# A sixth weight slot for the experts of a two-layer mixture-of-experts trunk, kept in the rows of the modulation

## The chip, the cores and the metric

The kernel runs on one core of a Trainium2 chip. What counts is the device time of one execution in microseconds, as the median over several runs. Its engines are TensorE (PE, whose weight loads the profile lists as PEld), VectorE (DVE), ScalarE (ACT), GpSimd (POOL) and SyncE (SP). SP computes nothing here: it issues the transfers of the weights from main memory, in order, and waits on semaphores ahead of them. Transfers are moved by 16 DMA engines.

## The reference, cut to what matters

Two layers. Each has a modulation, a mixer (Fourier, attention, recurrence), an output projection, and then a mixture of 64 experts of which every token takes 8:

```python
D_MODEL, DEPTH, N_EXPERTS, TOP_K, D_EXPERT = 1024, 2, 64, 8, 128      # 128 + 256 = 384 tokens
def _moe(h, p):
    ...                                             # sigmoid router, groups, the best 8 of 64
    hg = jnp.einsum('td,edf->tef', h, p['w_gate'])
    hu = jnp.einsum('td,edf->tef', h, p['w_up'])
    act = jax.nn.silu(hg) * hu * gates[:, :, None]
    routed = jnp.einsum('tef,efd->td', act, p['w_down'])
    shared = (jax.nn.silu(h @ p['ws_gate']) * (h @ p['ws_up'])) @ p['ws_down']
    return routed + shared
```

All is 32-bit. One expert has three matrices (gate, up, down) of 512 KB each, 1.5 MB in all (1.573 million bytes); the 64 experts of a layer are 100.7 million bytes.

## The kernel before, in words

After the router is done, VectorE and TensorE make a table: the experts sorted by how many tokens they have, and which rows of tokens each takes. The expert stage then runs 56 units, numbered 0 to 55, in a fixed order of kinds, seven to a turn, eight turns. A unit has 128 rows in two halves of 64. A "whole" unit is one large expert over both halves. A "single" unit is one expert on the first half; its second half is for the overflow of some larger expert (a "spare" load, whose transfer is left out when there is no overflow). A "pair" unit is two small experts, one on each half. So a turn takes eight experts' own weights, and 64 own loads ("own" 0 to 63) serve 56 units. How many tokens an expert has comes out of the router, so no weight can be requested before the table names the experts.

For each unit, GpSimd gathers its token rows from main memory with an indirect transfer (line 767), TensorE turns them (line 1171), multiplies them with gate and up in 32 instructions (line 1184), turns the result, and multiplies it with down in 8 instructions (line 1201). GpSimd scatters the result rows to main memory (line 774). In TensorE's order, unit n is: turn the rows of n+1, turn the activations of n-1, gate and up of n, down of n-1. The first matmul of line 1184 waits until gate and up of all its loads are there (`up_loaded`), the first of line 1201 until down is there (`down_loaded`). Gate and up of a slot count on one semaphore (`own_up_in`), 16 counts each, and TensorE waits for all 32; down counts on another.

Own weights live in slots of 12 KB in each of the 128 partitions (3 KB numbers: gate, up and down side by side). There are five: four in `slab` and one in `h_hi_slot`, both memory that the mixer has left by then. Spare loads have two slots in `ring`. Own load i goes into slot i mod 5. The transfers stand on SP in one order, a sorted list: first gate and up of the first five own and two spare loads, then their downs, all of which wait only for the table; then, for every later load, gate and up after the matmuls of line 1184 of the unit that used the slot last (bank `GU`, `bank2_full` below), and down after the matmuls of line 1201 of that unit (bank `Yb`, `bank5_full`). `load_part` reads the expert's number (line 662) and issues the transfers (line 668 for own, 670 for spare).

`mod_rows` holds rows of the modulation as they come from PSUM: [128, 2, 1024], 8 KB per partition. ScalarE writes them (`rows_of_modulation`) and TensorE turns them (line 846, `modT0` to `modT5`), the last of a layer ahead of the expert stage.

Of the kernel before, what the change touches and what calls it, by code (L numbers as in the profile page):

```python
# [22 lines left out]
P = 128  # L23
# [16 lines left out]
NXW = SINGLE  # L40
EMPTY = 65536
NOBODY = 255
OWN_SLOTS = 5
XBUF = 5


# [103 lines left out]

def trunk_program(nc, T, CF, CM, y_prompt, y_sample, new_k, new_v, new_state):
    DEPTH, _, _, DH, VD = T["cache_k"].shape[1], 0, 0, T["cache_k"].shape[3], T["cache_k"].shape[4]
    D = T["x_prompt"].shape[2]
    NJ = D // P
# [19 lines left out]
    with ctx:  # L174
        def sb(name, shape, dt=F32):
            return ctx.enter_context(nc.sbuf_tensor(name, shape, dt))

        def sem(name):
            return ctx.enter_context(nc.semaphore(name))
# [26 lines left out]
        slab_slots = [slab[:, i * 3 * D:(i + 1) * 3 * D] for i in range(4)]  # L206
# [3 lines left out]
        h_hi_slot = nc.alloc_sbuf_tensor_at("h_hi_slot", [P, 3 * D], F32, offset=h_hi_at)  # L210
# [36 lines left out]
        scond = sb("scond", [P, NJ, 2])  # L247
        mod = sb("mod", [P, 6, NJ, 2])
        gain = sb("gain", [P, NJ, 2])
        mod_rows = sb("mod_rows", [P, 2, D])  # L250
        scond_wide = sb("scond_wide", [P, NJ, GROUP])

        b_ada = sb("b_ada", [P, 6, NJ])
# [113 lines left out]
        def const(name):  # L367
# [8 lines left out]
        banks = Banks([ctx.enter_context(nc.psum_tensor(f"bank{b}", [P, 512], F32)) for b in range(8)],  # L376
                      [sem(f"bank{b}_full") for b in range(8)], [sem(f"bank{b}_empty") for b in range(8)], DEPTH)
# [54 lines left out]
        shared_in = sem("shared_in")  # L432
        own_up_in = [sem(f"own{s}_up_in") for s in range(OWN_SLOTS)]
        own_down_in = [sem(f"own{s}_down_in") for s in range(OWN_SLOTS)]
        spare_up_in = [sem(f"spare{s}_up_in") for s in range(NSLOT)]
# [114 lines left out]
        def slot_uses(kind, s):  # L550
            n, slots = (len(own_loads), OWN_SLOTS) if kind == "own" else (len(spare_loads), NSLOT)
            return sum(1 for i in range(n) if i % slots == s)
# [3 lines left out]
        def load_slot(kind, i):  # L556

            if kind == "own":
                s = i % OWN_SLOTS
                return (slab_slots[s] if s < 4 else h_hi_slot[:, :]), own_up_in[s], own_down_in[s], i // OWN_SLOTS  # L560
            s = i % NSLOT
            return ring[:, s, 0:3 * D], spare_up_in[s], spare_down_in[s], i // NSLOT

        def up_loaded(eng, l, kind, i):
            _, up_in, _, turn = load_slot(kind, i)
            eng.wait_ge(up_in, 32 * (l * slot_uses(kind, i % (OWN_SLOTS if kind == "own" else NSLOT)) + turn + 1))

        def down_loaded(eng, l, kind, i):
            _, _, down_in, turn = load_slot(kind, i)
            eng.wait_ge(down_in, 16 * (l * slot_uses(kind, i % (OWN_SLOTS if kind == "own" else NSLOT)) + turn + 1))  # L570

        def expert_slot(n, half):
            return load_slot(*loads_of_unit[n][half])[0]
# [42 lines left out]
        def slot_released(sp, l, b):  # L616

            prev = b - NSLOT
            if prev < 0:
                sp.wait_ge(slots_idle.sem, slots_idle.at(l, 0))  # L620
            elif prev in split_blocks:
                sp.wait_ge(w_lo_ready.sem, w_lo_ready.at(l, 2 * split_blocks.index(prev) + 2))
            elif prev in last_fill:
                banks.read(sp, *last_fill[prev])
            else:
                sp.wait_ge(slot_read, l * READS + sum(1 for k in range(prev + 1) if k not in last_fill and k not in split_blocks))
# [9 lines left out]
        @block.sync  # L636
        def _(sp):
            sp.dma_start(rows[:, 0, :], T["x_prompt"][0]).then_inc(consts_in, 16)
            sp.dma_start(rows[:, 1:3, :], T["x_sample"][0].rearrange("(i p) d -> p i d", p=P)).then_inc(consts_in, 16)
            sp.dma_start(consts[:, :], CF).then_inc(consts_in, 16)  # L640
            sp.dma_start(masks_f, CM.rearrange("m p t -> p m t")).then_inc(consts_in, 16)
            sp.dma_start(cond[:, 0, :], T["c_ctx"].rearrange("(p j) -> p j", j=NJ)).then_inc(consts_in, 16)
            sp.dma_start(cond[:, 1, :], T["c"][0].rearrange("(p j) -> p j", j=NJ)).then_inc(consts_in, 16)
            sp.dma_start(lb_all[:, :, :], T["lower_bounds"].rearrange("l d w -> l (d w)").partition_broadcast(P))\
              .then_inc(consts_in, 16)
            for l in range(DEPTH):
                banks.enter("layer", l)
                for b, (_, parts) in enumerate(fixed):
                    slot_released(sp, l, b)
                    for j, n, at, src in parts:  # L650
                        dst = ring[:, b % NSLOT, at:at + j * n].rearrange("p (j n) -> p j n", j=j)
                        sp.dma_start(dst, src(l)).then_inc(slot_full[b % NSLOT], 16)

                sources = (w_gate_all, w_up_all, w_down_all)
                expert = {}

                def load_part(kind, i, parts):

                    dst, up_in, down_in, _ = load_slot(kind, i)
                    w = own_loads[i][1] if kind == "own" else spare_loads[i][1]  # L660
                    if (kind, i) not in expert:
                        expert[kind, i] = sp.value_load(owner_i[0:1, w:w + 1], min_val=0, max_val=E - 1 if kind == "own" else NOBODY)
                    e = expert[kind, i]
                    for k in parts:
                        to = dst[:, k * D:(k + 1) * D]
                        full = down_in if k == 2 else up_in
                        if kind == "own":
                            sp.dma_start(to, sources[k][bass.ds(e + l * E, 1)].rearrange("o p n -> (o p) n")).then_inc(full, 16)
                        else:
                            sp.dma_start(to, sources[k][bass.ds((e & (E - 1)) + l * E, 1)].rearrange("o p n -> (o p) n"),  # L670
                                         cond=e < E).then_inc(full, 16)
                    if 2 in parts:
                        del expert[kind, i]

                banks.read(sp, "hgT", 1)
                sp.wait_ge(results_out, 48 * (l + 1))
                banks.wait_emptied(sp, "owner")
                steps = []
                for kind, loads, slots in (("own", own_loads, OWN_SLOTS), ("spare", spare_loads, NSLOT)):
                    for i, (n, w) in enumerate(loads):  # L680
                        if i < slots:
                            steps.append((-2, 2 * n + (kind == "spare"), kind, i, (0, 1), None))
                            steps.append((-1, 2 * n + (kind == "spare"), kind, i, (2,), None))
                        else:
                            m = loads[i - slots][0]
                            steps.append((2 * m, 2 * n, kind, i, (0, 1), m))
                            steps.append((2 * m + 3, 2 * n, kind, i, (2,), m))
                steps.sort(key=lambda x: x[:2])
                for _, _, kind, i, parts, m in steps:
                    if m is None:  # L690
                        if kind == "spare" and 0 in parts:
                            slot_released(sp, l, NFIX + i)
                    elif 0 in parts:
                        banks.read(sp, "GU", 0, m)
                    else:
                        banks.read(sp, "Yb", 0, m)
                    load_part(kind, i, parts)
            banks.enter("final")
            sp.wait_ge(x_ready.sem, x_ready.at(DEPTH, 0))
            sp.dma_start(final_g, T["final_g"].partition_broadcast(P)).then_inc(final_g_in, 16)  # L700
            for i in range(2):
                banks.wait_emptied(sp, "rows", i)
            sp.dma_start(y_prompt[0], rows[:, 0, :]).then_inc(y_out, 16)
            for i in range(2, 2 * NTILE):
                banks.wait_emptied(sp, "rows", i)
            sp.dma_start(y_sample[0].rearrange("(i p) d -> p i d", p=P), rows[:, 1:3, :]).then_inc(y_out, 16)
            sp.wait_ge(y_out, 32)
            sp.wait_ge(results_out, 48 * DEPTH)
# [1281 lines left out]
```

## Time and profile before

| what | value |
|---|---|
| median of 3 runs (lowest, highest) | 1668.26 us (1668.23, 1669.83) |
| the profiled execution: its own time, its span | 1670.65 us, 1668.2 us |
| PE busy | 1389.0 us, 83% of the span |
| DVE, ACT, POOL busy | 669.1, 407.8, 256.3 us |
| bytes moved by DMA | 386.83 MB, 232 GB/s on the mean |
| expert stage of layer 0, of layer 1 | about 413 to 786 us, 1229 to 1601 us of the span |

Times in the rows are microseconds from the first instruction. The DMA share is the mean busy share of the 16 DMA engines (a little over 1 can occur), so 0.75 means that on the mean 12 of them moved something. The time "to landing" of a transfer is from its issue to the last of its 16 counts on its semaphore.

### The profile page before, as it was taken

The numbers are of one execution on the slowest core, as the hardware profiler recorded it, in microseconds if no ns is written. First come the engines' busy times: TensorE is split into PE (matmuls) and PEld (weight loads), VectorE is DVE, ScalarE is ACT, GpSimd is POOL, SyncE is SP. The second block draws the span as 40 slices with busy tenths as digits, with TensorE's granted clock in tenths as the row PEclk, the third lists the DMA queues.
The fourth block names the chain that finished last, engine by engine and source line by source line (L and its number), as shares of the span: only waits on it lengthen the run. The fifth ranks groups of instructions, "written<-read, shape, count | busy, mean of one in ns | idle before, by whom it ended". The sixth has DMA issues, their size and how long they took to land.

```text
span 1668.2 us, 23905 instructions
## 1 busy us (share of the span) xinstructions
PE 1389.0 (83%) x8772; PEld 948.1 (57%) x8772; DVE 669.1 (40%) x1374; ACT 407.8 (24%) x788; POOL 256.3 (15%) x273
## 2 busy tenths in 40 slices
PE   4799687986999999997058996778879999999942
PEld 2598474964555555554028974667655555555521
DVE  4432668144333222222743347653614222222246
ACT  2223515121222222221013344231112222222201
POOL 2000000001232323221010000000023322323200
PEclk9799857977999999999578997699889999999975
DMA  9543202227899989994875322122299999999853
GB/s 320 214 167 143 107 4 103 87 88 286 327 357 342 345 320 335 334 325 174 364 247 192 113 102 101 41 102 101 98 379 358 358 344 339 336 327 322 304 219 149
DMA packets 128259, 386.83 MB, mean 232 GB/s; under 512 B 28464, under 2 KB 33392, under 8 KB 124944
## 3 DMA queue, kind: packets, MB, share of 16 engines
q1 hardware_dynamic: 89136, 299.18, 49.5%
q0 software_dynamic: 35552, 60.97, 10.1%
q10 hardware_dynamic: 3456, 25.17, 3.6%
q8 instruction: 71, 1.16, 0.3%
q14 instruction: 44, 0.36, 0.1%
HBM read 496.08 MB, written 64.75 MB: 336 GB/s over the span
## 4 chain that ended last, share of the span: by engine, by line
PE 64%; DVE 16%; DMA 13%; issue 2%; ACT 2%; SPq 1%; DVEq 0%; POOL 0%; POOLq 0%; ACTq 0%
PE bank L1184 21%; PE bank L1201 10%; PE bank L1171 6%; PE bank L1092 5%; PE bank L813 4%; PE bank L814 4%; PE bank L815 4%; DVE aT L1882 4%; DMA ring<-in_w_ada 3%; DMA h_hi_slot<-in_w_up 3%; DMA slab<-in_w_up 3%; DVE aT L1623 1%; DMA slab<-in_w_down 1%; PE bank L1108 1%; DMA ring<-in_w_in 1%
## 5 line engine op out<-in xcount | busy, mean ns | idle before, releaser
L1184 PE MATMUL bank<-slab,xT 128*64 128x256 f32 x1888 | 357.2, 386 | 12.3 <-issue 11.0
L1184 PEld LDWEIGHTS bank<-slab,xT 128*64 128x64 f32 x1888 | 209.4, 138 | 121.2 <-issue 28.9
L1184 PE MATMUL bank<-ring,xT 128*64 128x256 f32 x1184 | 273.1, 384 | 0.0
L774 POOL DMA_INDIRECT sums_scratch<-h,row_table x112 | 112.8, 1007 | 506.4 <-PE bank L1171 411.6
L1201 PE MATMUL bank<-slab,work 128*64 128x512 f32 x472 | 180.8, 593 | 2.9 <-DVE work L1871 1.9
L1865 DVE TENSOR_TENSOR work<-work,bank 128x128 f32<-128x128 f32 x112 | 32.2, 288 | 363.4 <-ACT work L1448 363.4
L1184 PEld LDWEIGHTS bank<-ring,xT 128*64 128x64 f32 x1184 | 156.9, 137 | 0.0
L1201 PE MATMUL bank<-ring,work 128*64 128x512 f32 x296 | 139.4, 593 | 0.0
L1448 ACT ACTIVATE work<-bank 128x128 f32<-128x128 f32 x112 | 31.1, 278 | 421.7 <-PE bank L1184 421.7
L1854 DVE COPY h<-bank 128x512 f32<-128x512 f32 x112 | 77.5, 692 | 129.3 <-PE bank L1201 129.3
L1535 DVE TENSOR_TENSOR w_lo<-ring,w_hi 128x2048 fp32r<-128x2048 f32 x24 | 55.0, 2292 | 121.3 <-ACT w_hi L1272 121.3
L1171 PEld LDWEIGHTS bank<-consts,big 128*128 128x128 f32 x544 | 61.1, 145 | 72.0 <-issue 51.1
L1848 DVE COPY xT<-bank 128x512 f32<-128x512 f32 x112 | 77.5, 692 | 58.6 <-PE bank L1171 58.4
L1435 ACT ACTIVATE xT<-bank 128x512 f32<-128x512 f32 x112 | 67.0, 598 | 118.7 <-PE bank L1171 118.7
L1171 PE MATMUL bank<-consts,big 128*128 128x128 f32 x544 | 77.8, 288 | 19.9 <-DMA big<-rows_scratch,token_table 19.9
L1184 PE MATMUL bank<-h_hi_slot,xT 128*64 128x256 f32 x512 | 89.7, 386 | 2.9 <-issue 2.4
L1201 PEld LDWEIGHTS bank<-slab,work 128*64 128x64 f32 x472 | 52.7, 137 | 69.0 <-issue 54.2
L1222 PE MATMUL bank<-consts,aT 128*128 128x128 f32 x48 | 11.8, 426 | 88.6 <-DVEq L1885 88.6
L1092 PE MATMUL bank<-big,ring 128*128 128x384 f32 x256 | 84.8, 487 | 0.0
L1441 ACT ACTIVATE h<-bank 128x512 f32<-128x512 f32 x112 | 66.9, 597 | 70.8 <-PE bank L1201 70.8
L767 POOL DMA_INDIRECT big<-rows_scratch,token_table x68 | 69.1, 1017 | 88.4 <-DVE token_table L1838 60.0
L1092 PEld LDWEIGHTS bank<-big,ring 128*128 128x128 f32 x256 | 80.1, 314 | 3.7 <-DVE mod L1507 0.2
(330 smaller groups left out, 2293.6 us busy)
## 6 DMA issues: line engine op xcount, KB each, us to landing
slab<-in_w_gate SPq DMA_DIRECT2D x104, 512.0 KB, 5.4
slab<-in_w_up SPq DMA_DIRECT2D x104, 512.0 KB, 19.0
slab<-in_w_down SPq DMA_DIRECT2D x104, 512.0 KB, 20.5
ring<-in_w_ada SPq DMA_DIRECT2D x24, 2048.0 KB, 8.7
ring<-in_w_gate SPq DMA_DIRECT2D x74, 512.0 KB
ring<-in_w_up SPq DMA_DIRECT2D x74, 512.0 KB
ring<-in_w_down SPq DMA_DIRECT2D x74, 512.0 KB
slab<-sums_scratch ACTq DMA_DIRECT2D x24, 1024.0 KB, 11.7
```

What stands on the lines that cost most here:

```text
L767: pool.indirect_dma_start(x_slots[n % XBUF], None, rows_dram, bass.IndirectOffsetOnAxis(ap=token_table[:, u:u + 1], axis=0), bounds_check= ...
L774: pool.indirect_dma_start(sums_dram, bass.IndirectOffsetOnAxis(ap=row_table[:, u:u + 1], axis=0), y_rows[:, n % 3, :], None, bounds_check= ...
L813: mm(out, a[0], b[0], start=start, stop=False)
L814: mm(out, a[0], b[1], start=False, stop=False)
L1092: last = mm(bk[:, 0:TOK], w[:, c, j:D:NJ], mixT[:, 4 * half + c, :], start=(half == 0 and c == 0), stop=(half == 1 and c == 3))
L1171: last = tr(bk[:, j * P:(j + 1) * P], x_slots[n % XBUF][:, (4 * half + j) * P:(4 * half + j + 1) * P], ident)
L1184: last = mm(bk[r, 0:2 * P].rearrange("p (k f) -> p k f", k=2), xT[:, n % 2, j, r], w[:, j, :, :], start=(j == 0), stop=(j == NJ - 1))
L1201: last = mm(bk[r, :], actT[:, n % 2, r], expert_slot(n, half)[:, 2 * D + c * 512:2 * D + (c + 1) * 512], start=True, stop=True)
L1435: banks.emptied(af(xT[:, n % 2, 0:4, :].rearrange("p j s -> p (j s)"), bk[:, :], ACT.Copy), "XTa")
L1441: banks.emptied(af(y_rows[:, n % 3, 0:512], bk[:, :], ACT.Copy), "Ya")
L1848: banks.emptied(copy(xT[:, n % 2, 4:8, :].rearrange("p j s -> p (j s)"), bk[:, :]), "XTb")
L1854: banks.emptied(copy(y_rows[:, n % 3, 512:1024], bk[:, :]), "Yb")
```

## The change

A sixth own slot is added. `mod_rows` grows from 8 KB to 12 KB per partition, which is the size of a slot, and becomes slot 5; own load i now goes into slot i mod 6, so own load 6 and all later ones have other slots and wait for other units than before. The two groups of transfers of own load 5 (gate and up, then down) move to the front, with those that wait only for the table; ahead of each, SP waits until the last rows of the modulation have been turned (`modT5`). Nothing is removed. TensorE's work and its order stay as they were.

```diff
-OWN_SLOTS = 5
+OWN_SLOTS = 6
...
-        mod_rows = sb("mod_rows", [P, 2, D])
+        mod_rows = sb("mod_rows", [P, 3, D])
...
             if kind == "own":
                 s = i % OWN_SLOTS
-                return (slab_slots[s] if s < 4 else h_hi_slot[:, :]), own_up_in[s], own_down_in[s], i // OWN_SLOTS
+                where = slab_slots[s] if s < 4 else h_hi_slot[:, :] if s == 4 else mod_rows[:, :, :].rearrange("p i d -> p (i d)")
+                return where, own_up_in[s], own_down_in[s], i // OWN_SLOTS
...
                 for _, _, kind, i, parts, m in steps:
                     if m is None:
+                        if (kind, i) == ("own", 5):
+                            banks.read(sp, "modT5", 1)
                         if kind == "spare" and 0 in parts:
```

The lines below line 559 move by one and those below the last edit by three, so line 668 of before is line 669 or, for the spare loads' 670, 671, and TensorE's line 1184 is line 1187.

SP, at the start of the expert stage of layer 0, before: the last of the loads that wait only for the table (own 4 in `h_hi_slot`), the downs, and then the first load that waits for a unit (`bank2_full` is bank GU), own 5 into `slab`.

```order
L662 TENSOR_LOAD owner_i
L662 ISA x2
L668 ISA
L668 DMA h_hi_slot<-in_w_gate 128x1024
L668 DMA h_hi_slot<-in_w_up 128x1024
L668 DMA slab<-in_w_down 128x1024
L670 DMA ring<-in_w_down 128x1024
L668 DMA slab<-in_w_down 128x1024 x2
L670 DMA ring<-in_w_down 128x1024
L668 DMA slab<-in_w_down 128x1024
L668 DMA h_hi_slot<-in_w_down 128x1024
L662 TENSOR_LOAD owner_i [waits bank2_full]
```

The same place with the change (`bank4_full` is the wait for `modT5`):

```order
L669 DMA h_hi_slot<-in_w_up 128x1024
L663 TENSOR_LOAD owner_i [waits bank4_full]
L663 ISA x2
L669 ISA
L669 DMA mod_rows<-in_w_gate 128x1024
L669 DMA mod_rows<-in_w_up 128x1024
L669 DMA slab<-in_w_down 128x1024
L671 DMA ring<-in_w_down 128x1024
L669 DMA slab<-in_w_down 128x1024 x2
L671 DMA ring<-in_w_down 128x1024
L669 DMA slab<-in_w_down 128x1024
L669 DMA h_hi_slot<-in_w_down 128x1024
```

Gate and up of own load 5 now stand ahead of the first downs; its down follows as the last of this group.

TensorE, at the start of unit 4 of layer 0, which uses own load 5, before:

```order
L1171 MATMUL bank<-consts,big 128x128 [waits bank1_empty]
L1171 MATMUL bank<-consts,big 128x128 x3
L1191 MATMUL bank<-consts,work 128x128 [waits bank3_empty,bank2_empty]
L1184 MATMUL bank<-slab,xT 64x256 [waits bank1_empty,bank0_empty,bank2_empty,spare0_up_in,own0_up_in]
L1184 MATMUL bank<-ring,xT 64x256
```

The same place with the change:

```order
L1174 MATMUL bank<-consts,big 128x128 [waits bank1_empty]
L1174 MATMUL bank<-consts,big 128x128 x3
L1194 MATMUL bank<-consts,work 128x128 [waits bank3_empty,bank2_empty]
L1187 MATMUL bank<-mod_rows,xT 64x256 [waits bank1_empty,bank0_empty,bank2_empty,spare0_up_in,own5_up_in]
L1187 MATMUL bank<-ring,xT 64x256
```

The instructions are the same; the weights of unit 4 come from `mod_rows`, and the wait is for slot 5 and no longer for the second filling of slot 0.

## Rows read from the trace of the kernel before

**Rows 1.** Busy time of TensorE, share of the span, instructions.
```profile
PE 1389.0 (83%) x8772; PEld 948.1 (57%) x8772; DVE 669.1 (40%) x1374; ACT 407.8 (24%) x788; POOL 256.3 (15%) x273
```

**Rows 2.** Chain that ended last, expert stages: start, us, what; 32 matmuls a unit.
```profile
418.71 3.60 PE bank L1184 x32
...
547.77 3.63 PE bank L1184 x32
...
616.26 5.33 PE bank L1184 x32
...
758.98 3.67 PE bank L1184 x32
...
771.96 3.60 PE bank L1184 x32
...
1234.60 3.60 PE bank L1184 x32
...
1586.78 3.60 PE bank L1184 x32
```

**Rows 3.** Stretches of layer 0; the last two columns are DMA share and GB/s.
```profile
400.00:420.00 20.00, 10.86 (x71) 7.62 (x73) 2.56 (x5) 2.07 (x4) 6.05 (x6) 0.66 0.96 378
420.00:440.00 20.00, 20.00 (x157) 11.67 (x155) 5.60 (x12) 4.42 (x9) 5.18 (x6) 1.00 0.83 284
440.00:560.00 120.00, 120.00 (x911) 69.41 (x908) 40.24 (x83) 27.40 (x56) 37.60 (x37) 1.00 0.96 355
560.00:760.00 200.00, 191.36 (x1438) 112.48 (x1438) 55.33 (x119) 43.32 (x88) 59.38 (x59) 0.99 0.92 329
```

**Rows 4.** DMA issues from 418 to 425 us: count, size, median us to landing.
```profile
slab<-in_w_gate SPq DMA_DIRECT2D x2, 512.0 KB, 4.2
slab<-in_w_up SPq DMA_DIRECT2D x2, 512.0 KB, 6.1
```

**Rows 5.** DMA issues from 640 to 720 us, the same columns.
```profile
slab<-in_w_gate SPq DMA_DIRECT2D x11, 512.0 KB, 4.8
slab<-in_w_up SPq DMA_DIRECT2D x11, 512.0 KB, 20.5
```

**Rows 6.** Short stretches after the first burst of loads, both layers; DMA share, GB/s last.
```profile
416.00:424.00 8.00, 8.00 (x66) 4.53 (x62) 1.47 (x4) 1.75 (x4) 0.00 (x0) 1.00 0.71 279
424.00:432.00 8.00, 8.00 (x64) 5.01 (x64) 3.02 (x6) 2.07 (x4) 2.02 (x2) 1.00 0.80 272
432.00:440.00 8.00, 8.00 (x67) 4.76 (x65) 2.29 (x6) 1.47 (x3) 3.16 (x4) 1.00 0.91 290
1232.00:1236.00 4.00, 4.00 (x37) 2.69 (x35) 1.18 (x3) 0.88 (x2) 0.00 (x0) 1.00 0.69 253
1236.00:1256.00 20.00, 20.00 (x157) 11.62 (x155) 5.60 (x12) 4.42 (x9) 5.32 (x6) 1.00 1.00 363
```

**Rows 7.** SP's issues around 397 us: start, us, what.
```profile
396.85 0.38 SPq L668 DMA_DIRECT2D h_hi_slot<-in_w_up  x1
397.32 0.38 SPq L668 DMA_DIRECT2D slab<-in_w_down  x1
```

**Rows 8.** DMA issue at 397.3 us (own 0's down), us to landing.
```profile
slab<-in_w_down SPq DMA_DIRECT2D x1, 512.0 KB, 14.3
```

**Rows 9.** DMA issue at 400.3 us (own 4's down), us to landing.
```profile
h_hi_slot<-in_w_down SPq DMA_DIRECT2D x1, 512.0 KB, 22.9
```

**Rows 10.** DMA issue at 1217.4 us (own 4's down, layer 1), us to landing.
```profile
h_hi_slot<-in_w_down SPq DMA_DIRECT2D x1, 512.0 KB, 20.6
```

**Rows 11.** SP's issues of one slot's down: ns of the issue, shortest, median, longest.
```profile
L668 SPq DMA_DIRECT2D h_hi_slot<-in_w_down x24: 343/385/4157, 400.3 to 1554.4; - x24
```

**Rows 12.** Chain at the first unit of layer 0: first gather, first down.
```profile
402.09 8.98 DMA big<-rows_scratch,token_table
...
422.31 1.72 PE bank L1201 x8
```

**Rows 13.** TensorE's turning of the last modulation rows, 360 to 380 us, first and last start.
```profile
L846 PE MATMUL bank<-consts,mod_rows x8: 272/274/276, 368.4 to 369.1; 128*128 128x128 f32 x8
```

## The prediction

> **What bounds the kernel now.** I read the page first. TensorE is busy for 83% of the span [rows 1], so what can be won lies in the stretches in which it waits. The change acts in the two expert stages alone, so I then followed the chain that ended last through them. There the reader sees one steady step. Unit 1 of layer 0 starts its gate and up at 418.71 us and unit 21 at 547.77, and 129.06 us over 20 units are 6.453 us a unit, with TensorE busy throughout. That is TensorE's own pace, and nothing that moves weights can make it shorter. Later the step stretches: unit 31 starts at 616.26 and unit 52 at 758.98, 142.72 us for 21 units, or 6.80 us a unit. Unit 54 starts at 771.96. From unit 1 to unit 54 are 353.25 us, where 53 steps of 6.453 would be 342.0; so 11.2 us are lost in layer 0. In layer 1 the same two units start at 1234.60 and 1586.78, which is 352.18 us, and 10.2 us are lost [rows 2]. Together 21.4 us, and no slot can bring more.
>
> The lost time is waiting for weights, and the question is what makes them late. If there were too few slots, a load would be requested too late and then arrive at its usual speed. If the DMA engines were too slow, it would be requested early and arrive slowly. The stretches and the landings tell these apart. At 418 to 425 us, with five slots, the parts land 4.2 and 6.1 us after their issue [rows 4]. At 640 to 720 us, with the same five slots and the same sizes, the median time for up is 20.5 us [rows 5]. Five slots at one steady pace of units do not make a transfer three times slower; a queue that has grown does. So from some point on the loads are late because the engines are behind, and the slots only set how long the queue may get.
>
> But the DMA share falls while the loads are latest: 0.96 from 440 to 560 us and 0.92 with 329 GB/s from 560 to 760 [rows 3]. So some of the 16 engines have nothing to do while others are behind. Rows 5 show which share of them. Gate and up of a slot are issued one behind the other, are of one size and count on one semaphore. The view gives gate the first 16 of the 32 counts and up the rest. The first half of the counts is there after 4.8 us and the last after 20.5 us [rows 5]. So about half of the engines are through with both parts at once, and the other half is some 16 us behind. A load counts only when its last count is in, so the late half sets the pace: 6.80 us a unit against TensorE's 6.453 [rows 2]. What the late half has more of, the rows do not tell; the gathered and scattered token rows are the candidate, as they need not fall evenly on the engines.
>
> In the Trainium skill, "DMA: Bandwidth & Descriptors", section "The descriptor swizzle", the first 64 partitions of a transfer belong to eight of the engines and the last 64 to the other eight. By that rule the late half would be the one that carries the first half of each unit's rows, which is the filled one in a single unit; no row here names an engine.
>
> **The change, part by part.** *The sixth slot's first filling.* Own load 5 was requested when unit 0 was done with its gate and up; now it is requested behind own 4, at about 397 us [rows 7]. It is the only load for which a queue that is empty now can be filled. All later loads are requested one place earlier too, but into a late half that has a queue already: one place earlier in such a queue is a longer wait in it, not an earlier landing. So the gain is the idle time of the late half between the first burst and the growth of the queue, and no more than the time of one load: 1.573 million bytes at the 378 GB/s of the burst [rows 3], or 4.2 us.
>
> Layer 0: from 416 to 440 us the share is 0.71, 0.80 and 0.91 in three stretches of 8 us [rows 6]. The mean idle time is 2.3 + 1.6 + 0.7 = 4.6 us. Which half had it? Own 4's down, issued at 400.3 us, landed after 22.9 us [rows 9], at 423.2 us. Until then the late half was at work, so the first 2.3 us belong to the other half. Of the 2.3 us behind 424 the late half can have all or nothing; I take about half, 1.1 us. Bounds: 0 and 4.2 us.
>
> Layer 1: the share is 0.69 from 1232 to 1236 us and 1.00 from then on [rows 6], so 1.2 us are idle on the mean. Own 4's down, issued at 1217.4, landed after 20.6 us [rows 10], at 1238.0 us, behind that hole. So the late half had none of it; I take 0.1 us. Bounds: 0 and 1.2 us.
>
> *The rest of the queue.* From then on the late half works without a break in both versions and has the same bytes to move before the last late load is in. That load lands earlier by the time filled above, and by no more. Where the queue is long, even SP is held at the issue: 0.39 us on the median for one slot's down, 4.16 us at the longest [rows 11]. A sixth slot's load would then be held as well. Cost and gain: nothing.
>
> *Three more transfers in the burst.* Gate and up of own 5 go ahead of the first downs. They push own 0's down back by 2 x 524288 bytes at 378 GB/s, 2.8 us. It was issued at 397.32 us [rows 7] and landed after 14.3 us [rows 8], at 411.6 us; TensorE wants it at 422.31 us [rows 12]. The cover is 10.7 us, so this costs nothing; without the cover it would cost 2.8 us a layer.
>
> *The two added waits on SP.* `modT5` is turned by 369.4 us (the last starts at 369.1 and takes 0.27) [rows 13], and SP reaches the wait behind the issue at 396.85 us [rows 7]. It never waits; behind it stand all later loads, so a real wait would hold them all, but there is none. Nothing. TensorE reads the weights of every sixth load from another address of the same memory, with the same instructions. Nothing.
>
> The sum is -1.1 - 0.1 = -1.2 us. The profiled execution took 1670.65 us, 2.39 us more than the median of 1668.26; it would take 1669.45 us, and the median 1667.1 us.
>
> **The rivals.** *The whole hole counts.* If the 16 engines were evenly late, every idle share after the burst would be worth its full time: 4.2 us in layer 0 (the hole of 4.6 holds one load) and 1.2 us in layer 1, 5.4 us, so 1662.9 us. For it: the holes are there [rows 6]. Against it: the holes lie where the last downs of the burst had not landed [rows 9, 10], and half of the counts come 16 us after the others [rows 5].
>
> The Trainium skill, "DMA: Bandwidth & Descriptors", section "Specifications", gives a core about 358 GB/s of main memory, which would make the engines late together and give this rival's time. The trace shows 378 GB/s in the burst and 329 when the loads are latest [rows 3], so this limit is not what holds here.
>
> *Depth is what lacks.* If a load were late because its slot came free too late, one more slot would give each load about 5.6 us more (a unit's 6.453 us times seven units over eight loads), and all waits would go: -21.4 us, 1646.9 us. For it: every later load waits for a unit. Against it: the time to landing grew from 6.1 to 20.5 us with the slots unchanged [rows 4, 5].
>
> *Slower.* The first unit waits for its gathered rows, which land 8.98 us after their issue at 402.09 us [rows 12]. If they queued behind own 5's gate and up, which are now ahead of them, the stage would start 2.8 us later in each layer: 5.6 us, 1673.9 us. It decides as soon as the rows queue behind the weights and not beside them. Against it: own 4's down, issued 1.8 us before the rows, took 22.9 us [rows 9] and they took 8.98, so they pass the weights.
>
> *It does nothing.* If SP were held at the issue in the burst, own 5 would not start earlier: 1668.3 us. The issues there took 0.38 us [rows 7], so this is unlikely, and it hardly differs from my forecast.
>
> **How the numbers follow.** My forecast (only the late half's idle time) has 0.66, and "does nothing" 0.02; both lie within 0.2% of the time before, 3.3 us, which is about what a measurement of this kernel can tell from no change. The whole hole has 0.18 and depth 0.08, both faster; the gathers have 0.06, slower. So faster 0.26, same 0.68, slower 0.06. The range takes in the first rival with its 5.4 us and a little more, 1662.0, and on the other side the highest run shown, 1669.8; what is left out, depth and slower, has 0.14. The forecast's own range is 1664.9 to 1669.8.
>
> **What would show it.** With the change, the DMA share from 416 to 440 us should be near 1 in layer 0, own 5's parts should be issued at about 397 us, and the time to landing should still grow to 20 us or more, with gate at about 5. The step from unit 31 to unit 52 should still be near 6.8 us, and unit 54 should start about 1 us earlier. If that step falls to 6.45 us, the weights were late for want of slots, and I am wrong. If unit 54 of layer 0 starts 4 us earlier, the holes were the late engines' too.

## The result, and the profile after

The changed kernel takes 1658.25 us (median of 4 runs, 1657.02 to 1658.66) where the kernel before takes 1669.05 us in the runs beside it (1668.23 to 1669.88). The ratio is 0.9934, 95% interval 0.9917 to 0.9951: 10.8 us faster. Forecast were 1667.1 us and no measurable change; the range ended at 1662.0. A second series of the same kernel gave 0.9927 [0.9902, 0.9953]. Three of all executions behind this text took 8 to 30% longer at a lower granted clock (one of the kernel before, one each of two kernels below); the ratios leave them out, the medians do not.

TensorE has the same work as before; it only waits less [rows 1]. The page after:

```profile
PE 1385.6 (84%) x8772; PEld 949.0 (57%) x8772; DVE 669.1 (40%) x1374; ACT 407.5 (25%) x788; POOL 255.6 (15%) x273
```

The line numbers of TensorE's three steps of a unit are three higher after, so L1187 is the gate and up. The chain that ended last, read at the same units as in [rows 2] (start, us, what):

```profile
418.00 3.60 PE bank L1187 x32
...
547.07 3.60 PE bank L1187 x32
...
611.61 3.60 PE bank L1187 x32
...
749.12 3.67 PE bank L1187 x32
...
762.10 3.60 PE bank L1187 x32
...
1227.07 3.60 PE bank L1187 x32
...
1574.33 3.60 PE bank L1187 x32
```

Read the differences. Unit 1 to unit 21 of layer 0 take 129.07 us, as before. From unit 31 (611.61) to unit 52 (749.12) are 137.51 us, 6.55 us a unit where it was 6.80. From unit 1 to unit 54 are 344.1 us, so 2.1 us are lost against 53 steps of 6.453, where it was 11.2; in layer 1 347.26 us and 5.3 us, where it was 10.2. Together 14.1 of the 21.4 us of waits are gone.

The stretches after, in the order of [rows 3] and [rows 6] (the last two columns are DMA share and GB/s):

```profile
420.00:440.00 20.00, 20.00 (x157) 11.68 (x155) 5.60 (x12) 4.41 (x9) 5.89 (x6) 1.00 0.93 341
440.00:560.00 120.00, 120.00 (x911) 69.50 (x909) 40.60 (x84) 27.89 (x57) 36.79 (x37) 1.00 0.97 354
560.00:760.00 200.00, 198.07 (x1508) 116.21 (x1510) 57.08 (x123) 44.48 (x92) 60.18 (x60) 1.00 0.92 330
416.00:424.00 8.00, 8.00 (x66) 4.77 (x61) 2.09 (x5) 1.80 (x5) 0.00 (x0) 1.00 1.00 374
424.00:432.00 8.00, 8.00 (x66) 4.77 (x66) 2.82 (x7) 2.02 (x4) 2.64 (x3) 1.00 0.83 297
432.00:440.00 8.00, 8.00 (x67) 4.79 (x65) 1.87 (x4) 1.47 (x3) 3.25 (x4) 1.00 1.00 379
1232.00:1236.00 4.00, 4.00 (x35) 2.71 (x35) 1.58 (x3) 0.77 (x2) 1.70 (x2) 1.00 1.02 394
```

The holes at 416 us and at 1232 us are filled, as expected; the one from 424 to 432 us hardly, 0.83 for 0.80. From 560 to 760 us the share is 0.92 in both kernels, although TensorE works 198.07 us there and not 191.36: in the kernel after, that stretch holds the end of the loads. Up to 740 us, while loads still come in both, the engines do more after. First before, then after:

```profile
560.00:740.00 180.00, 172.69 (x1297) 101.56 (x1297) 49.73 (x107) 38.90 (x79) 53.34 (x53) 0.99 0.92 330
```

```profile
560.00:740.00 180.00, 178.60 (x1361) 104.36 (x1363) 51.48 (x111) 40.07 (x83) 56.21 (x56) 1.00 0.95 338
```

The landings from 640 to 720 us, against [rows 5], and SP's issues of one slot's down, against [rows 11] (ns: shortest, median, longest):

```profile
slab<-in_w_up SPq DMA_DIRECT2D x9, 512.0 KB, 21.5
...
slab<-in_w_gate SPq DMA_DIRECT2D x8, 512.0 KB, 6.8
```

```profile
L669 SPq DMA_DIRECT2D h_hi_slot<-in_w_down x20: 333/903/2385, 404.7 to 1536.5; - x20
```

Up still takes 21.5 us from issue to landing and gate far less. SP is held much more: 0.90 us on the median where it was 0.39. So a single load is served no sooner after its issue; the loads stand in a longer line, part of it ahead of SP's issue, and each has one place more of time before it is wanted.

Not all of the 14.1 us reach the end: the span is 11.9 us shorter (1668.2 to 1656.3). Most of the rest is given back between the stages: from unit 54 of layer 0 to unit 1 of layer 1 are 464.97 us where it was 462.64, 2.3 us more. First the kernel before, then after (busy times, then granted clock, DMA share, GB/s):

```profile
772.00:1229.00 457.00, 335.76 (x1724) 261.42 (x1724) 219.07 (x451) 120.17 (x225) 24.24 (x30) 0.83 0.42 156
```

```profile
762.00:1222.00 460.00, 339.90 (x1729) 265.23 (x1730) 219.75 (x452) 120.34 (x225) 24.20 (x30) 0.80 0.42 155
```

The two stretches are cut at whole microseconds; by the units' starts, from unit 54 to unit 0 of layer 1, they are 457.1 and 459.5 us. The mean granted clock is 0.80 there instead of 0.83. In the traces of all kernels here this stretch takes 456.7 to 461.9 us, the balanced ones at the upper end, so 2.3 us in one pair of traces is little to go by. Why the clock differs was not tried.

### The profile page after: what moved, and what is told of

It reads as the page before. It is cut to its first block, busy times and chain, and to the rows that moved or that the text cites. A ratio compares the mean times of both kernels' runs of the same rounds, so it can differ in the third digit from the quotient of the medians.

```text
span 1656.3 us, 23905 instructions
## 1 busy us (share of the span) xinstructions
PE 1385.6 (84%) x8772; PEld 949.0 (57%) x8772; DVE 669.1 (40%) x1374; ACT 407.5 (25%) x788; POOL 255.6 (15%) x273
## 3 DMA queue, kind: packets, MB, share of 16 engines
q0 software_dynamic: 35552, 60.97, 10.2%
## 4 chain that ended last, share of the span: by engine, by line
PE 72%; DVE 16%; DMA 7%; issue 2%; ACT 2%; SPq 0%; DVEq 0%; POOL 0%; POOLq 0%; ACTq 0%
PE bank L1187 25%; PE bank L1204 12%; PE bank L1174 7%; PE bank L1095 5%; PE bank L816 4%; PE bank L817 4%; PE bank L818 4%; DVE aT L1885 4%; DMA ring<-in_w_ada 3%; DVE aT L1626 1%; PE bank L1111 1%; DMA ring<-in_w_in 1%; PE bank L835 1%; DMA big<-rows_scratch,token_table 1%; PE bank L1021 1%
## 5 line engine op out<-in xcount | busy, mean ns | idle before, releaser
L1187 PE MATMUL bank<-slab,xT 128*64 128x256 f32 x1696 | 311.4, 385 | 2.1 <-issue 2.1
L1187 PE MATMUL bank<-ring,xT 128*64 128x256 f32 x1184 | 273.0, 384 | 0.0
L1187 PEld LDWEIGHTS bank<-slab,xT 128*64 128x64 f32 x1696 | 180.9, 138 | 94.2 <-issue 16.3
L1204 PE MATMUL bank<-slab,work 128*64 128x512 f32 x424 | 158.1, 592 | 1.9 <-DVE work L1874 1.9
L1187 PEld LDWEIGHTS bank<-ring,xT 128*64 128x64 f32 x1184 | 157.1, 138 | 0.0
L1275 ACT ACTIVATE w_hi<-ring 128x2048 fp32r<-128x2048 f32 x24 | 45.9, 1914 | 141.8 <-PE bank L818 86.9
L1204 PEld LDWEIGHTS bank<-slab,work 128*64 128x64 f32 x424 | 46.4, 137 | 57.3 <-issue 46.5
## 6 DMA issues: line engine op xcount, KB each, us to landing
slab<-in_w_up SPq DMA_DIRECT2D x88, 512.0 KB, 20.5
```

What stands on the lines that cost most here:

```text
L1187: last = mm(bk[r, 0:2 * P].rearrange("p (k f) -> p k f", k=2), xT[:, n % 2, j, r], w[:, j, :, :], start=(j == 0), stop=(j == NJ - 1))
L1204: last = mm(bk[r, :], actT[:, n % 2, r], expert_slot(n, half)[:, 2 * D + c * 512:2 * D + (c + 1) * 512], start=True, stop=True)
```

## The experiments

Each kernel's time stands beside the kernel before on the same chip: 1670.49 us in the series with own 5's two kernels and balanced five and six, 1669.26 in that with the two kernels cut at load 24, four and seven, 1668.7 in that of the others. "Lost" is the time from unit 1 to unit 54 less 53 x 6.453 us, from the starts of the units in each trace, layer 0 / layer 1.

| kernel | median us | ratio [95%] | lost, us |
|---|---|---|---|
| before, five slots | 1669.05 | | 11.2 / 10.2 |
| changed, six slots | 1658.25 | 0.9934 [0.9917, 0.9951] | 2.1 / 5.3 |
| the same again | 1654.43 | 0.9927 [0.9902, 0.9953] | 2.5 / 3.8 |
| own 5 not requested early | 1656.83 | 0.9914 [0.9890, 0.9937] | 3.3 / 4.7 |
| only own 5 early | 1669.74 | 0.9994 [0.9983, 1.0006] | 12.7 / 8.3 |
| six for loads 0 to 11 | 1666.58 | 0.9990 [0.9975, 1.0005] | 8.7 / 7.5 |
| six for loads 0 to 23 | 1663.00 | 0.9969 [0.9951, 0.9986] | 7.7 / 7.2 |
| six from load 24 on | 1661.56 | 0.9953 [0.9936, 0.9970] | 6.7 / 7.8 |
| four slots | 1696.76 | 1.0171 [1.0145, 1.0196] | 24.1 / 21.2 |
| seven slots, one spare slot | 1684.41 | 1.0085 [1.0058, 1.0112] | 15.0 / 19.5 |
| six slots, one spare slot | 1668.36 | 0.9999 [0.9982, 1.0015] | 6.8 / 13.0 |
| balanced, four slots | 1651.71 | 0.9902 [0.9878, 0.9925] | 0.0 / 0.0 |
| balanced, five slots | 1651.77 | 0.9884 [0.9867, 0.9901] | 0.0 / 0.0 |
| balanced, six slots | 1651.31 | 0.9878 [0.9855, 0.9901] | 0.0 / 0.0 |

One layer's loss in one trace is good to some 1.5 to 2 us (the second row against the third, the first against the fifth); the sums agree better, 7.4 and 6.3, 21.4 and 21.0. Within a layer it can be more: up to unit 24 of layer 0 "six from load 24 on" has five slots as before, and loses 4.1 us there where the kernel before loses 0.5.

### What brings the gain: the early request or the standing slot?

*Own 5 not requested early.* Six slots, but own 5 waits for unit 0 as before.

```
-                        if i < slots:
+                        if i < min(slots, 5) or kind == "spare" and i < slots:
...
-                            m = loads[i - slots][0]
+                            m = loads[max(i - slots, 0)][0]
```

> Six slots, but own load 5 is requested only after unit 0 (gate and up after its gate and up, down after its down), so no load more is requested in the first burst. The reason of my forecast (only the first, early filling counts): the gain goes, 1666 to 1669 us. Theory of the late half (half of the DMA engines are the limit, and the sixth slot fills their idle time behind the burst): own 5 and own 6 are then requested together at about 418 us, before the late half is through with the burst at 424 us, so its idle time is filled all the same: 1658 to 1661 us. Theory of depth (with five slots every load is requested too late): 1658 to 1661 us too.

1656.83 us: the whole gain without the early request. So the reason of the forecast fails; the two theories beside it said the same here.

*Only own 5 early.* Own 5 is requested ahead of the stage, and all later loads wait for the unit five places ahead, as before.

```
-                            m = loads[i - slots][0]
+                            m = loads[i - min(slots, 5)][0]
```

> Six slots and the early request of own load 5, but every load from own 6 on waits for the unit of the load five places ahead, as with five slots. If the early filling were the whole gain, 1658 to 1660 us. Theory of the late half: the early load moves the late half's idle time behind it and does not fill it, since the next requests come as before; little of the gain, 1665 to 1669 us. Theory of depth: none of the gain, 1667 to 1669 us.

1669.74 us: nothing of the gain, as the theory of depth said; the theory of the late half had little of it. Its trace shows more, in the columns of [rows 6]:

```profile
416.00:424.00 8.00, 8.00 (x69) 4.94 (x67) 1.47 (x4) 1.24 (x4) 0.00 (x0) 1.00 0.85 337
424.00:432.00 8.00, 8.00 (x61) 4.63 (x58) 2.56 (x5) 2.18 (x5) 2.02 (x2) 1.00 0.65 246
432.00:440.00 8.00, 8.00 (x64) 4.71 (x64) 2.76 (x6) 1.87 (x4) 2.78 (x3) 1.00 0.90 294
```

The early load fills the hole at 416 us (0.85 for 0.71) and digs a deeper one behind it (0.65 for 0.80), because no further load is requested. A load moved ahead only moves the hole. The one filling that the prediction counted as the whole gain is worth nothing.

### Are the late engines the cause?

*Balanced.* In every odd unit the two halves of a unit's rows are exchanged, so that the filled half of single units lies on partitions 0 to 63 and 64 to 127 in turn. Nothing is left out; the vector engine has two more small instructions a layer. The six-slot version has the same edit on top of the change.

```
-LAYER_DVE = 157
+LAYER_DVE = 159
...
-                loads_of_unit.append((first, second))
+                loads_of_unit.append((first, second) if u % 2 == 0 else (second, first))
...
+                after(ts(slot_i[:, 0, :], slot_i[:, 0, :], 1, WIN, ALU.arith_shift_right, ALU.bitwise_and))
+                after(tt(slot_i[:, 1, :], slot_i[:, 1, :], slot_i[:, 0, :], ALU.bitwise_xor))
```

> The kernel before with five slots, but in units of odd number the two halves change places (the filled half of a single unit stands on partitions 64 to 127 then; two more operations of VectorE on 24 numbers a layer), so that the token rows of the units fall on all DMA engines in turn. Theory of the late half: no half is late any more; the waits for weights of 11.2 and 10.2 us go nearly all, 1647 to 1653 us with five slots, and gate and up land at about the same time. Theory of depth: nothing changes, 1668 to 1670 us.

> The same exchange of halves in the kernel with six slots. Theory of the late half: TensorE's own pace is the limit in both, so the same time as with the exchange and five slots within 2 us, 1647 to 1652 us. Theory of depth: as with six slots alone, 1657 to 1660 us.

1651.77 and 1651.31 us, as the theory of the late half said. No unit of either layer waits for weights any more, with five slots as with six. Balanced with five slots, the landings from 640 to 720 us read

```profile
slab<-in_w_gate SPq DMA_DIRECT2D x12, 512.0 KB, 5.0
slab<-in_w_up SPq DMA_DIRECT2D x12, 512.0 KB, 6.8
```

Up lands 6.8 us after its issue where it took 20.5 [rows 5]: the late counts are gone. So the side of the partitions on which the token rows lie is what makes a part of the counts late. That agrees with the Trainium skill, "DMA: Bandwidth & Descriptors", section "The descriptor swizzle", by which eight of the engines write the first 64 partitions of a transfer and the other eight the last 64; no row names an engine.

*Fewer slots, uneven and balanced.* The kernel before with own loads waiting for the unit four places ahead, and the same with the halves exchanged as above:

```
-                        if i < slots:
+                        if i < min(slots, 4):
...
-                            m = loads[i - slots][0]
+                            m = loads[i - min(slots, 4)][0]
```

> The kernel before with one slot less: own loads wait for the unit four places ahead. Both theories say slower; the size tells what a slot is worth on this side. If a slot is worth about one load's time once in a layer (5.6 us), plus what TensorE loses by the way: 1680 to 1690 us, ratio 1.006 to 1.013. If the late half gets less done with fewer requests in its queue, the waits grow with every unit: over 1695 us, ratio over 1.016.

> Four slots, as in the kernel with one slot less, but with the two halves of the rows exchanged in every odd unit, so that the rows of single units fall on both halves of the partitions in turn. Theory: slots are needed only to bridge the unevenness of the DMA engines, so even loads need few: 1650 to 1656 us, ratio 0.988 to 0.992, where the uneven kernel with four slots took 1696.8. Rival: each load needs a certain time from its slot to its landing whatever the balance, and four slots are too few for it: over 1665 us.

Uneven 1696.76 us, balanced 1651.71 us. Uneven, the higher of the two forecasts holds (over 1695 us); balanced, the theory and not its rival. Four slots cost 23.9 us more lost time than five when the engines are uneven, and nothing when they are even. The landings say the same, first four uneven, then four balanced:

```profile
slab<-in_w_gate SPq DMA_DIRECT2D x10, 512.0 KB, 4.7
slab<-in_w_up SPq DMA_DIRECT2D x10, 512.0 KB, 14.8
```

```profile
slab<-in_w_gate SPq DMA_DIRECT2D x12, 512.0 KB, 4.5
slab<-in_w_up SPq DMA_DIRECT2D x12, 512.0 KB, 7.2
```

With four uneven slots up lands *earlier* after its issue (14.8 us) than with five (20.5), and TensorE waits twice as long. The time to landing is the length of a line, and the slots set how long the line can get. That time does not tell whether the line is too long or too short.

### Where in the stage is the slot worth something?

*Six slots for the first 24 loads of a layer, then five, and the mirror image.*

```
-                            m = loads[i - slots][0]
+                            m = loads[i - (min(slots, 5) if i >= 24 else slots)][0]
```

```
-                        if i < slots:
+                        if i < min(slots, 5):
...
-                            m = loads[i - slots][0]
+                            m = loads[max(i - (min(slots, 5) if i < 24 else slots), 0)][0]
```

> Six slots as in the changed kernel for the first 24 own loads of a layer; from load 24 on each load waits for the unit five places ahead, as in the kernel before. All waits of TensorE for weights lie behind unit 22 in both kernels, so the loads that it waits for have five slots here. Theory A (the slot pays where the late half has no queue yet, at the start of the stage; once there is a queue of 15 us or more, a request one place later lands at the same time): nearly the whole gain of 11 us stays, ratio 0.993 to 0.995. Theory B (a load lands about 20 us after its request, so each load must be requested one place earlier): the gain is lost, ratio 0.999 to 1.001.

> The mirror image: five slots for the first 24 own loads of a layer (own 5 waits for unit 0), six from load 24 on, when the time to landing of an up is 18 us. Theory A (a request one place earlier into a queue is a longer wait, not an earlier landing): no gain, ratio 0.998 to 1.001, and up takes 24 us or more from load 24 on. Theory B (each load one place earlier): the whole gain, ratio 0.992 to 0.994, and up lands about 20 us after its request as before.

1663.00 and 1661.56 us: by the ratios 5 and 8 us of the 11 to 12, so neither theory holds as put (the interval of the second still overlaps that of the whole gain). The lost times add up: 6.5 us less than before with the early part, 7.0 us less with the late part, 14.1 us with both. In the mirror image the sixth slot comes when an up already takes 18 us to land, and it still takes away most of what is lost late in layer 0: from unit 31 to unit 52 it loses 1.0 us, where the kernel before loses 7.2 and the kernel that drops to five slots at load 24 loses 6.1. From 520 to 600 us an up takes 21.5 us to land there, not the 24 or more of theory A.

*Six slots for the first 12 loads only* (the first of the two edits above with 12 in place of 24).

> Six slots for the first 12 own loads of a layer only, five from load 12 on. If what the early requests bring is the filling of the DMA engines' idle time at the start of layer 0's stage (the six-slot kernel with five from load 24 on lost 6.9 us there and 6.5 in layer 1, the kernel before 10.4 and 9.2): 3 to 4 us less lost in layer 0 and nothing in layer 1, ratio 0.997 to 0.998. If it takes a standing sixth slot through the growth of the queue: ratio 0.999 to 1.001.

1666.58 us, an interval that takes in 1, and 5.1 us less lost in the traces. The filling at the start of the stage alone brings little. This kernel also shows the place where the prediction's rule holds. From own 12 on five slots are back. Up of own 13 is issued at 455.47 us in the kernel with six throughout and at 462.90 here. First that kernel, then this one:

```profile
slab<-in_w_up SPq DMA_DIRECT2D x1, 512.0 KB, 12.6
```

```profile
slab<-in_w_up SPq DMA_DIRECT2D x1, 512.0 KB, 5.9
```

Counted from unit 1's start (416.96 and 418.72 us), it is requested 5.7 us later here and lands 6.7 us sooner after its issue, so even 1 us earlier. A place in the line given up is no time lost yet. But it is lost on the way. The kernel before requests the loads from 13 to 30 at the same times as this one, within 0.6 us. Up of own 14, issued at 468.87 us before and at 469.47 here:

```profile
h_hi_slot<-in_w_up SPq DMA_DIRECT2D x1, 512.0 KB, 13.1
```

```profile
slab<-in_w_up SPq DMA_DIRECT2D x1, 512.0 KB, 6.0
```

Up of own 30, issued at 559.06 us in both:

```profile
slab<-in_w_up SPq DMA_DIRECT2D x1, 512.0 KB, 21.1
```

```profile
slab<-in_w_up SPq DMA_DIRECT2D x1, 512.0 KB, 19.5
```

The first twelve loads gave this kernel a lead of 6.5 us at load 14. If the late engines worked without a break in both kernels, the lead would still be there at load 30; 1.6 us are left, and unit 31 waits again. So with the shorter line the late engines do less.

### Would a seventh slot bring more?

*Seven slots for own loads:* the ring's second slot is the seventh, and the spare loads keep one slot. The control has six slots and one spare slot.

```
-OWN_SLOTS = 6
+OWN_SLOTS = 7
+SPARE_SLOTS = 1
...
-            s = i % NSLOT
-            return ring[:, s, 0:3 * D], spare_up_in[s], spare_down_in[s], i // NSLOT
+            s = i % SPARE_SLOTS
+            return ring[:, s, 0:3 * D], spare_up_in[s], spare_down_in[s], i // SPARE_SLOTS
```

> Seven slots for own loads: the second slot of the ring serves as the seventh, and spare loads have one slot in place of two (two loads in layer 0 and three in layer 1 use them). After the sixth slot 1.2 us of waits are left in layer 0 and 4.3 us in layer 1. If depth still lacks, they go: 5.5 us below the changed kernel, 1653 us, ratio 0.990. If the late half is now behind all the same, or the sixth slot has filled what was idle: the changed kernel's time, 1658 us, ratio 0.993.

> Control for the kernel with seven slots: six slots for own loads as in the changed kernel, but one slot for spare loads in place of two. If the loss of the seven-slot kernel (1684.4 us) comes from the single spare slot, which SP has to wait for in the middle of its list: 1678 to 1690 us, and the seventh slot is worth the difference of the two. If the loss comes from the seventh slot itself: 1658 to 1660 us.

1684.41 and 1668.36 us. Much of the loss comes at the start of the stage. Unit 2's spare load, which stood in the first group of transfers, now waits for the one slot until unit 0 is done with it: in layer 0 its up is issued at 417.96 us with seven slots and at 414.88 in the control. Unit 2 then starts about 11 and 7 us later. The chain with seven slots shows the wait at unit 2 of either layer (control: 0.85 us in layer 0; in layer 1 0.71 and 0.81 us and a wait of 5.49 ahead of a down):

```profile
424.16 4.78 issue
428.94 6.32 PE bank L1190 x32
...
1243.46 4.24 issue
1247.70 6.54 PE bank L1190 x32
```

Neither of the theories above covers this: the single spare slot costs some 12 us on its own (0.9999 against 0.9927), and with the seventh slot some 14 us more (1.0085 against 0.9999). Why unit 2's load lands so much later with seven slots was not tried. Behind unit 6, where both run on their own slots, seven slots lose 7.5 / 4.4 us and six with one spare slot 5.8 / 3.7. So the seventh slot brings nothing visible there; as the kernel is disturbed, this is weak evidence.

## Why the prediction was wrong

**Right: the diagnosis.** TensorE's pace is 6.453 us a unit with nothing to wait for (all three balanced kernels lose 0.0 us on it), 21.4 us were lost to weights, and a part of the DMA engines was late. Balancing the rows takes all of the waits away.

**Right: the costs.** The added waits and transfers cost nothing. Own 5's gate and up are issued at 397.79 and 398.22 us, behind own 4's. Own 0's down, put at 2.8 us later, lands 2.1 us later, long before it is wanted. The gathered rows still pass the weights: 8.67 us where it was 8.98 [rows 12]. The slower rival did not come about.

**Wrong: the step "All later loads are requested one place earlier too, but into a late half that has a queue already: one place earlier in such a queue is a longer wait in it, not an earlier landing."** It fails twice. First, in layer 0 the queue was not there at loads 6 to 8. The issues at 431 us before and at 422 us after are the same load, own 7:

```profile
slab<-in_w_up SPq DMA_DIRECT2D x1, 512.0 KB, 6.7
```

```profile
slab<-in_w_up SPq DMA_DIRECT2D x1, 512.0 KB, 9.5
```

Issued 8.4 us earlier and landing 2.8 us later after its issue, it lands 5.6 us earlier, and 4.9 us earlier counted from unit 1's start: most of the price of one place in the list, where the prediction had 1.1 us for everything. From then on the lead stays: the ups of loads 8 to 36 land 2.9 to 8.6 us earlier counted from unit 1, 5.6 on the median. In layer 1, where the engines have a smaller hole at first (0.69 for 4 us, [rows 6]), the loads 8 to 18 land no more than 1.2 us earlier, so there the rule was right for that stretch.

Second, the next step fails: "From then on the late half works without a break in both versions." That a lead of 6.5 us at load 14 shrinks to 1.6 at load 30 when five slots are back, at the same requests, contradicts it. The trace of before also shows a break, at the first large wait, unit 31 of layer 0. Chain, SP's issues and stretches of the kernel before:

```profile
613.70 2.56 issue
616.26 5.33 PE bank L1184 x32
```

```profile
614.61 0.34 SPq L668 DMA_DIRECT2D slab<-in_w_down  x1
622.35 0.34 SPq L668 DMA_DIRECT2D slab<-in_w_gate  x1
```

```profile
616.00:619.00 3.00, 2.74 (x14) 1.83 (x16) 0.00 (x0) 0.00 (x0) 0.48 (x1) 0.54 0.94 333
619.00:623.00 4.00, 4.00 (x30) 2.10 (x26) 0.29 (x1) 0.79 (x2) 0.00 (x0) 0.92 0.40 161
```

TensorE stands for 2.56 us until a late up is in (own 36, issued at 594.1, landed after 22.0 us). It then works at a granted clock of 0.54, near the lower of its two levels, and needs 5.33 us for 3.60 us of work. Its slot comes free that much later, and SP has nothing to request from 614.61 to 622.35 us. The engines run dry: from 619 to 623 us the DMA share is 0.40, 6.4 of 16. That is fewer than eight, so not even a half was at work throughout; a landing time of 20 us meant that *some* engine of the sixteen was late, not that all eight were. After the change own 36's up lands 6.1 us earlier counted from unit 1, so there is no wait at unit 31. The share in the same four microseconds, and in the four that lie as far behind the start of unit 31, is

```profile
619.00:623.00 4.00, 4.00 (x34) 2.06 (x30) 0.29 (x1) 0.71 (x2) 1.53 (x2) 1.00 0.97 352
...
614.35:618.35 4.00, 4.00 (x29) 2.12 (x27) 1.34 (x3) 1.47 (x3) 0.03 (x1) 1.00 0.99 358
```

So a wait also empties the line. That such a gap makes the later waits is not shown: the ups requested right behind it, own 40 and 41, land 15.2 and 17.4 us after their issue, sooner than those before, and the next wait of more than 0.3 us is at unit 38. What the runs do show is that the late engines do more with a longer line, and that the lead is kept only while the slot stands. That fits a worth spread over the stage (half of it comes from loads behind 24) and a first filling that is worth nothing alone.

The waits also have a place that the prediction did not look at. Before, the steps into units 24, 31, 38, 45 and 52 carry 7.8 of the 11.2 us lost in layer 0 and 6.2 of the 10.2 in layer 1. These are the pair units, every seventh, which need two own loads at once.

**The mis-sized term** is therefore -1.2 us for the slot, which measures -14.1 us in the two stages and -11.9 us in the span. The rival "depth is what lacks" named the right remedy as long as the engines are uneven, though not the root: balanced, four slots lose nothing. Its price, -21.4 us, was half as much again as the 14.1 measured, as 7.4 us of waits stay. Its counter-argument, that the time to landing grew with the slots unchanged, was no argument against it: four slots have the shorter landings and the longer waits. The rival "the whole hole counts" would have given 5.4 us from holes after the burst; the kernel with six slots for the first 12 loads loses 5.1 us less, but its time shows 1.7 us, with an interval from 4.2 us faster to 0.8 slower.

**What would show it** had named the decisive view: if the step from unit 31 to 52 fell to 6.45 us, the weights were late for want of slots. It fell to 6.55. Its other sign, unit 54 of layer 0 starting 4 us earlier, came too, with 9.9 us.

**Open.** With a late engine that never stops, a longer line could not make the loads come faster; that they do means that no engine is late all the time, or that the late one does stop. When it stops, and why it stops more often with a shorter line, no trace here shows directly, nor which engines are late from unit to unit. Why 0.80 of the clock is granted between the stages instead of 0.83 is open too.

## What to carry to other kernels

A long time from issue to landing says that a line exists, not that a longer line is useless: look for short stretches with a low DMA share in the middle of it, and for gaps in the issuing queue, before calling the engines saturated. Such a stretch is a question and no proof: the balanced kernel with five slots has a share of 0.67 from 564 to 568 us and waits for nothing. Moving one load ahead of the others only moves the hole; a slot counts when all later requests move with it. And where half of a transfer's counts come early and half late, even out what the engines carry before buying memory for depth: here the exchange of two halves in every other unit gives 16 to 19 us against the kernel before, with four or five slots, and the sixth slot then gives nothing.

## What the runs showed of the hardware

Where token rows lie among the partitions decides whether a part of a load's counts comes late: with single units' rows always on partitions 0 to 63, up's counts were complete after 20.5 us, with the sides taken in turn after 6.8 us, at the same bytes. SP's issue of one slot's down takes 0.34 us on the median with four slots, 0.39 with five and 0.90 with six while the rows are uneven; with balanced rows it takes 0.34 us with six slots too:

```profile
L668 SPq DMA_DIRECT2D h_hi_slot<-in_w_down x24: 332/343/1589, 423.3 to 1584.2; - x24
```

That is the row with four slots. A wait of 2.56 us of TensorE was followed by a granted clock of 0.54 for 3 us, which made 5.33 us of 3.60, so this wait cost 1.7 times its length. Not every wait does that: behind one of 2.35 us at 710.07 the same instructions took 3.67 us.
